# Moving the softmax's subtraction, its row sums and part of the score scaling from VectorE to ScalarE in a two-layer streaming-encoder kernel

## Chip, cores and metric

The kernel runs on the 8 cores of one Trainium2 chip, as one program with different inputs. The metric is the device time of the slowest core, in microseconds. Each core has TensorE (PE, matmuls), VectorE (DVE), ScalarE (ACT), GpSimd (POOL), and a queue (SP) from which most DMAs are issued. Each engine works through its own instructions in order and waits on semaphores where another engine's result is needed.

## What is computed

Two layers of one mixer block over 1024 tokens of width 1024. In a layer one projection of the normed input feeds four branches, each with a gate; their outputs are merged, projected and added to the input. The change touches only branch A, an attention over a window of 128 keys with 8 query heads, 2 key heads and a sink per head:

```python
s = jnp.einsum('bcqhgd,bckhd->bchgqk', qb, kb) * scale
s = jnp.where(valid, s, -jnp.inf)
m = jnp.maximum(jnp.max(s, axis=-1, keepdims=True), sink)
p = jnp.exp(s - m)
p = p / (jnp.sum(p, axis=-1, keepdims=True) + jnp.exp(sink - m))
o = jnp.einsum('bchgqk,bckhd->bcqhgd', p.astype(vb.dtype), vb)
```

## The kernel before

Each core owns 128 tokens (tile OWN) and computes again what it needs of the 128 before them (tile PREV), so that no core talks to another. In layer 0 nearly every projection is made for OWN and for the last 64 tokens of PREV; in layer 1 most are made for OWN alone.

The weights come as a stream of 98 "units" of 1 MB, four 128x512 tiles each. A unit goes through three engines. ScalarE casts it to the rounded high part `whi` (`split_hi`, line 637), VectorE makes the low part `wlo` as raw minus high (`split_lo`, through the helper on line 874), and TensorE multiplies with both (`unit`, line 485): first the high part's matmuls, which need `whi`, then the low part's, which need `wlo`. The high parts are made three units ahead of TensorE. A unit of layer 1 that is made for OWN alone is 12 matmuls of 512 columns; one of layer 0 is 20.

The order of all work is one list per layer (`steps_of`): units, and between them "jobs", which are small pieces of TensorE work (transposes, scores, pooling, probabilities by values). Every engine walks the same list and does its own part of each entry; so an engine that waits at one entry holds back all its later entries, its weight splits among them. Around the change the list of layer 1 is: `U`, `ZA` (units 0, 1), score job (kv 0 and 1), `ZB` 0, `ZB` 1, pool job 0, `ZD` 0, pool job 1, `ZD` 1, transposes of branch C ("turn C"), `MC0` 0, transposes of the probabilities ("probt 2"), `MC0` 1, "probt 3", `BC0`, `MC1` 0, and on. In layer 0 there are three key chunks instead of two, and two score jobs: the first, after `ZA`, holds chunks 1 and 2, the second, after `ZB` 0, holds chunk 3 alone.

At the step of a unit ScalarE first casts the unit that is three further on, then empties the panel that has just been finished (gates with Silu, merges with Sigmoid); at a job it copies the result out of PSUM. VectorE works on panels first and then makes the low part, also three units ahead.

Jobs use two PSUM banks in turn (`job_bank`, `JOB % 2`). Before job n TensorE waits until job n-2 has been taken out of the same bank (`job_taken`). So turn C waits for the copy of pool job 0, probt 2 for the copy of pool job 1, and probt 3 for turn C, whose last reader is VectorE's `make_lo`.

The softmax is in four places. VectorE scales the scores and adds the mask (line 1099), takes the maximum (line 979), and subtracts it from all scores with a broadcast (line 985, recorded under 874); `softmax_shift` then signals `shifted`. At step `ZB` 1 ScalarE takes the exponential of all scores in one instruction (line 859), then of the sinks, and signals `exped`. At step `ZD` 0 VectorE's `softmax_divide` sums the rows (line 994), adds the sinks, takes the reciprocal and multiplies.

Of the kernel before, what the change touches and what calls it, by code (L numbers as in the profile page):

```python
# [6 lines left out]
F32 = mybir.dt.float32  # L7
F32R = mybir.dt.float32r
ACT = mybir.ActivationFunctionType
AX = mybir.AxisListType  # L10
# [5 lines left out]
P = 128  # L16
# [69 lines left out]
def chunks_of(layer):  # L86

    return (1, 2, 3) if layer == 0 else (2, 3)
# [86 lines left out]
def hybrid_block(nc, x_own, x_prev, wstream, cols, rows, norm_cols, sgu_wt, pool_mix, rope, ident_in, bands, mask_in, conv_taps, to_waves, from_waves, out):  # L175
    ctx = ExitStack()
    with ctx:
        cursor = [(nc.sbuf_base + 31) // 32 * 32]

        def place(name, shape, dt=F32, at=None):  # L180
            n = 4
            for v in shape[1:]:
                n *= v
            if at is None:
                at = cursor[0]
                cursor[0] = at + (n + 31) // 32 * 32
                assert cursor[0] <= nc.sbuf_usable_end, (name, cursor[0], nc.sbuf_usable_end)
            return nc.alloc_sbuf_tensor_at(name, shape, dt, offset=at)

        def sem(name):  # L190
            return ctx.enter_context(nc.semaphore(name))

        def by_layer(name):
            return [sem(f"{name}{layer}") for layer in range(LAYERS)]
# [66 lines left out]
        rms = place("rms", [P, 2, 2])  # L261
        rstd = place("rstd", [P, 2])
        qk_ms = place("qk_ms", [P, 2, HEADS])
        stats = place("stats", [P, 2, 6])
        mv = place("mv", [P, 2, 2])
        vstd = place("vstd", [P, 2])
# [1 line left out]
        smax = place("smax", [P, 12])  # L268
        ssink = place("ssink", [P, 12])
        ssum = place("ssum", [P, 12], F32, at_smax)  # L270
        eps = place("eps", [P, 1])

        psum = ctx.enter_context(nc.psum_tensor("psum", [P, 8, W], F32))
# [20 lines left out]
        qk_squared, qk_summed, qk_root = by_layer("qk_squared"), by_layer("qk_summed"), by_layer("qk_root")  # L294
        rope_turned, qk_roped = by_layer("rope_turned"), by_layer("qk_roped")
        v_var, v_root, v_normed = by_layer("v_var"), by_layer("v_root"), by_layer("v_normed")
        shifted, exped, probs = by_layer("shifted"), by_layer("exped"), by_layer("probs")
        branch_made = by_layer("branch_made")
        wave_made = by_layer("wave_made")
# [31 lines left out]
        def done(L, *key):  # L331
            return job_done[JOB[L, key] % 2], JOB[L, key] // 2 + 1

        def job_sem(L, *key):
            return job_taken[JOB[L, key] % 2]

        def job_free(L, *key):
            return job_taken[JOB[L, key] % 2], JOB[L, key] // 2 + 1
# [288 lines left out]
        def _(act):  # L627
# [126 lines left out]
            def job(L, key):  # L754
                kind = key[0]
                bank = job_bank(L, *key)
                blocks = bank.rearrange("p (j q) -> p j q", j=WT)
                if kind == "turn" and key[1] in "AB":

                    act.wait_ge(turn_prod[L], prod_count(L, *key))  # L760
                    make_hi(L, key, prod_t)
                    return
                if kind in ("score", "wave", "conv"):
                    return
                act.wait_ge(*done(L, *key))
                if kind in ("h", "turn", "mix"):
                    make_hi(L, key, blocks)
                elif kind == "k":
                    k0 = tokens(L, PREV).start
                    nc.scalar.copy(k_t[:, k0:], bank[:, k0:2 * P]).then_inc(job_sem(L, *key), 1)  # L770
                elif kind == "q":
                    at = slice(2, 4) if key[1] == OWN else slice(0, 2)
                    for c in range(2):
                        op = nc.scalar.copy(q_t[:, at.start + c, :, :], blocks[:, :, c * CHUNK:(c + 1) * CHUNK])
                    op.then_inc(job_sem(L, *key), 1)
                elif kind == "taps":
                    if L:
                        act.wait_ge(wave_made[L - 1], 1)
                    nc.scalar.copy(taps_f[:, key[1], :], bank).then_inc(job_sem(L, *key), 1)
                elif kind == "sgu":  # L780
                    act.wait_ge(wave_made[L], 1)
                    for g in range(WT):
                        op = nc.scalar.activation(sg[:, key[1], g * P:(g + 1) * P], blocks[:, g, :], ACT.Identity,
                                                  bias=colb[:, L, C_SB + g:C_SB + g + 1])
                    op.then_inc(job_sem(L, *key), 1)
                elif kind == "pool":
                    n = pooled_tokens(L)
                    nc.scalar.copy(pooled[:, 2 * key[1]:2 * key[1] + 2, 0:n],
                                   bank[:, 0:2 * TOKENS].rearrange("p (g t) -> p g t", g=2)[:, :, 0:n]).then_inc(job_sem(L, *key), 1)
                elif kind == "probt":  # L790
                    i = chunks_of(L).index(key[1])
                    nc.scalar.copy(prob_t[:, i, :, :], blocks).then_inc(job_sem(L, *key), 1)
                elif kind == "pv":
                    c = key[1]
                    nc.scalar.copy(attn_t[:, :, c * CHUNK:(c + 1) * CHUNK],
                                   bank[:, 0:2 * P].rearrange("p (j q) -> p j q", j=WT)).then_inc(job_sem(L, *key), 1)
                elif kind == "poolmix":
                    n = pooled_tokens(L)
                    for e in range(2):
                        g = 2 * key[1] + e  # L800
                        op = nc.scalar.activation(pool_t[:, g, 0:n], bank[:, e * TOKENS:e * TOKENS + n], ACT.Copy,
                                                  scale=colb[:, L, C_PS + g:C_PS + g + 1])
                    op.then_inc(job_sem(L, *key), 1)
# [4 lines left out]
            for L in range(LAYERS):  # L808
                for kind, key in STEPS[L]:
# [44 lines left out]
                    if key == ("ZB", 1):  # L854

                        act.wait_ge(shifted[L], 1)
                        n = 4 * len(chunks_of(L))
                        scores = score[:].rearrange("p c g k -> p (c g) k")
                        nc.scalar.activation(scores[:, 0:n, :], scores[:, 0:n, :], ACT.Exp)
                        nc.scalar.activation(ssink[:, 0:n], ssink[:, 0:n], ACT.Exp).then_inc(exped[L], 1)  # L860
                    if i < units_in(name) - 1:
                        continue
# [9 lines left out]
        def _(dve):  # L872
            def tt(out_, a, b, op):
                return nc.vector.tensor_tensor(out_, a, b, op)  # L874
# [99 lines left out]
            def softmax_shift(L):  # L974

                n = 4 * len(chunks_of(L))
                scores = score[:].rearrange("p c g k -> p (c g) k")[:, 0:n, :]
                dve.drain()  # L978
                nc.vector.tensor_reduce(smax[:, 0:n], scores, AX.X, ALU.max)
                dve.drain()  # L980
                sinks = colb[:, L, C_SINK:C_SINK + 4]
                for c in range(len(chunks_of(L))):
                    tt(smax[:, 4 * c:4 * c + 4], smax[:, 4 * c:4 * c + 4], sinks, ALU.max)
                dve.drain()
                tt(scores, scores, smax[:, 0:n].unsqueeze(2).to_broadcast([P, n, P]), ALU.subtract)
                for c in range(len(chunks_of(L))):
                    op = tt(ssink[:, 4 * c:4 * c + 4], sinks, smax[:, 4 * c:4 * c + 4], ALU.subtract)
                op.then_inc(shifted[L], 1)

            def softmax_divide(L):  # L990
                n = 4 * len(chunks_of(L))
                scores = score[:].rearrange("p c g k -> p (c g) k")[:, 0:n, :]
                dve.wait_ge(exped[L], 1)
                nc.vector.tensor_reduce(ssum[:, 0:n], scores, AX.X, ALU.add)
                dve.drain()
                tt(ssum[:, 0:n], ssum[:, 0:n], ssink[:, 0:n], ALU.add)
                dve.drain()
                nc.vector.reciprocal(ssum[:, 0:n], ssum[:, 0:n])
                dve.drain()
                tt(scores, scores, ssum[:, 0:n].unsqueeze(2).to_broadcast([P, n, P]), ALU.mult).then_inc(probs[L], 1)  # L1000
# [72 lines left out]
            def job(L, key):  # L1073
# [18 lines left out]
                    make_lo(L, key, prod_t)  # L1092
                elif kind == "score":
                    i, kv = key[1:]
                    n = len(chunks_of(L)[2 * i:2 * i + 2])
                    dve.wait_ge(*done(L, *key))
                    at = slice(2 * kv, 2 * kv + 2)
                    for c in range(2 * i, 2 * i + n):
                        op = nc.vector.scalar_tensor_tensor(score[:, c, at, :], blocks[:, 2 * (c - 2 * i):2 * (c - 2 * i) + 2, :], SCALE,
                                                            masks[:, c + L, :].unsqueeze(1).to_broadcast([P, 2, P]), ALU.mult, ALU.add)  # L1100
                    op.then_inc(job_sem(L, *key), 1)
                    if 2 * i + n == len(chunks_of(L)) and kv:
                        softmax_shift(L)
                elif kind == "wave":
                    dve.wait_ge(*done(L, *key))
# [261 lines left out]
```

## Time and profile before

| | us |
|---|---|
| median of 3 runs | 453.99 (453.85 to 454.17) |
| the profiled execution, its own time | 453.73 |
| its span, from the first to the last instruction, core 1 | 451.9 |
| spans of the 8 cores | 450.0 to 451.9 |
| TensorE busy | 433.4 (96%) |
| VectorE busy | 357.1 (79%) |
| ScalarE busy | 305.2 (68%) |
| GpSimd busy | 69.9 (15%) |

The time is the slowest core's, and its span is the stretch from its first to its last instruction; 1.8 us of the time lie outside the span. Shares of busy time are averages over both layers. TensorE's granted clock is at its higher level throughout, and the records of a matmul are longer than the distance between two matmul starts, since they overlap; so what counts for TensorE is the start of each piece of work and the idle time in brackets, not the sum of durations. Likewise on ScalarE and VectorE the start of the next instruction lies before the end that the record of the one before gives.

### The profile page before, as it was taken

How to read it: one execution, taken by the hardware profiler on the slowest of the kernel's cores; microseconds unless marked ns; L12 is line 12 of the kernel's file. 1: busy time of each engine (PE TensorE's matmuls, PEld its weight loads, DVE VectorE, ACT ScalarE, POOL GpSimd, SP SyncE). 2: the span in 40 equal slices, each digit the busy share in tenths (PEclk: the TensorE clock that was granted, in tenths of full speed). 3: DMA queues.
4: the chain of work that ended last, by engine and by line, in shares of the span. 5: the costliest groups of instructions: out<-in, count | busy, mean ns of one | idle time of the engine just before them, and what ended most of it. 6: DMA issues, size and time to landing. Idle time of an engine off the chain costs nothing.

```text
span 451.9 us, 5383 instructions; the slowest of 8 cores (450.0 to 451.9 us)
## 1 busy us (share of the span) xinstructions
PE 433.4 (96%) x2012; PEld 347.0 (77%) x2012; DVE 357.1 (79%) x343; ACT 305.2 (68%) x338; POOL 69.9 (15%) x60
## 2 busy tenths in 40 slices
PE   0999999999999999999999999999999999999987
PEld 0788878888888777788888887885888877787765
DVE  0575499758896657689989779777999997899994
ACT  3677763685596657295756547878399897599650
POOL 2000400000000210507589000000000000222200
PEclk9999999999999999999999999999999999999999
DMA  7999975775555555469986657675589999999901
GB/s 183 344 335 280 339 251 186 219 270 215 192 186 198 220 185 200 149 226 289 312 268 241 227 190 260 212 271 186 199 281 327 344 309 312 290 311 338 350 10 46
DMA packets 16794, 110.17 MB, mean 244 GB/s; under 512 B 2114, under 2 KB 2498, under 8 KB 3968
## 3 DMA queue, kind: packets, MB, share of 16 engines
q1 hardware_dynamic: 16624, 108.45, 70.8%
q10 hardware_dynamic: 144, 1.38, 1.1%
q8 instruction: 16, 0.26, 0.2%
q14 instruction: 10, 0.08, 0.1%
HBM read 109.30 MB, written 0.52 MB: 243 GB/s over the span
## 4 chain that ended last, share of the span: by engine, by line
PE 71%; DVE 14%; DVEq 5%; issue 4%; ACT 3%; DMA 2%; SPq 0%; ACTq 0%
PE psum L485 64%; DVE wlo L874 8%; PE psum L493 3%; DMA xs<-x_prev 2%; ACT whi L637 1%; PE psum L603 1%; DVEq L1063 1%; DVE prod L874 1%; PE psum L532 1%; DVEq L1154 1%; PE psum L574 1%; DVEq L978 1%; DVE qk L874 1%; PE psum L584 1%; DVEq L920 1%
## 5 line engine op out<-in xcount | busy, mean ns | idle before, releaser
L874 DVE TENSOR_TENSOR wlo<-raw,whi 128x2048 fp32r<-128x2048 f32 x98 | 229.9, 2370 | 15.5 <-ACT whi L637 13.0
L637 ACT CAST whi<-raw 128x2048 fp32r<-128x2048 f32 x98 | 186.2, 1914 | 23.3 <-PE psum L485 14.6
L485 PE MATMUL psum<-whi,act_t 128*128 128x512 f32 (+1 forms) x752 | 186.4, 393 | 1.9 <-DVE act_t L874 1.6
L485 PEld LDWEIGHTS psum<-whi,act_t 128*128 128x128 f32 x752 | 136.6, 190 | 33.3 <-issue 6.9
L485 PE MATMUL psum<-wlo,act_t 128*128 128x512 f32 (+1 forms) x376 | 96.7, 384 | 1.1 <-DVE wlo L874 1.1
L485 PEld LDWEIGHTS psum<-wlo,act_t 128*128 128x128 f32 x376 | 68.7, 188 | 16.2 <-DVE wlo L874 2.7
L1197 POOL TENSOR_TENSOR mixed<-mixed,prod 128x512 f32<-128x512 f32 x8 | 20.4, 2545 | 163.5 <-DVE prod L874 162.9
L485 PE MATMUL psum<-whi,fold_t 128*128 128x512 f32 (+1 forms) x160 | 41.8, 384 | 0.0
L485 PE MATMUL psum<-wlo,fold_t 128*128 128x512 f32 (+1 forms) x160 | 41.8, 384 | 0.0
L485 PE MATMUL psum<-whi,branch_t 128*128 128x512 f32 x160 | 40.8, 401 | 0.0
L874 DVE TENSOR_TENSOR fold<-psum,fold_lo 64x512 f32<-64x512 f32 x28 | 19.4, 694 | 26.9 <-ACT fold_lo L658 26.5
L658 ACT COPY fold_lo<-psum 64x512 f32<-64x512 f32 x28 | 16.1, 576 | 35.1 <-PE psum L485 35.0
L485 PEld LDWEIGHTS psum<-whi,branch_t 128*128 128x128 f32 x160 | 29.5, 188 | 6.8 <-issue 1.0
L485 PEld LDWEIGHTS psum<-whi,fold_t 128*128 128x128 f32 x160 | 29.6, 188 | 6.1
L485 PEld LDWEIGHTS psum<-wlo,fold_t 128*128 128x128 f32 x160 | 29.6, 188 | 5.9
L485 PE MATMUL psum<-wlo,branch_t 128*128 128x512 f32 x96 | 24.6, 392 | 0.0
L1197 POOL TENSOR_TENSOR mixed<-fold,merge 64x512 f32<-64x512 f32 x2 | 4.7, 2327 | 113.5 <-DVE fold L874 113.5
L485 PEld LDWEIGHTS psum<-wlo,branch_t 128*128 128x128 f32 x96 | 17.9, 188 | 4.3 <-DVE wlo L874 0.6
L1197 POOL TENSOR_TENSOR fold<-fold,merge 64x512 f32<-64x512 f32 x4 | 13.5, 3369 | 37.1 <-DVE fold L874 37.1
L1197 POOL TENSOR_TENSOR turned<-ropes,rowb 128x32 f32<-128x32 f32 x32 | 16.4, 546 | 14.9 <-DMA ropes<-rope 14.9
L493 PE MATMUL psum<-ident,xs 128*128 128x128 f32 x32 | 5.8, 312 | 11.0 <-DMA xs<-x_own 7.1
L891 DVE SCALAR_TENSOR_TENSOR act_t<-psum,norm_g,act_t 128x128 fp32r<-128x128 f32 x24 | 6.7, 344 | 11.8 <-ACT act_t L646 11.8
(136 smaller groups left out, 327.7 us busy)
## 6 DMA issues: line engine op xcount, KB each, us to landing
raw<-wstream SPq DMA_DIRECT2D x98, 1024.0 KB, 6.6
rowb<-rows SPq DMA_DIRECT2D x1, 1344.0 KB, 17.9
rowb<-rows ACTq DMA_DIRECT2D x1, 1344.0 KB, 7.9
band<-bands SPq DMA_DIRECT2D x1, 640.0 KB, 10.4
xs<-x_own SPq DMA_DIRECT2D x2, 256.0 KB, 7.5
xs<-x_prev SPq DMA_DIRECT2D x2, 256.0 KB, 9.6
sguw<-sgu_wt SPq DMA_DIRECT2D x1, 512.0 KB, 15.5
mixw<-pool_mix SPq DMA_DIRECT2D x1, 512.0 KB, 11.2
```

The source lines that it names most:

```text
L485: mm = nc.tensor.matmul(panel_bank(L, name, t)[:, 0:width], side, weights[part][:, k, :], start=part == HI and kk == 0 and n == 0, stop=pa ...
L493: mm = nc.tensor.transpose(bank[:, j * P + rows.start:j * P + rows.stop], source[rows, j * P:(j + 1) * P], ident[rows, rows])
L532: mm = nc.tensor.matmul(bank, to_f[rows, t, key[1], :], glu[rows, t, :], start=t == OWN, stop=t == PREV)
L574: mm = nc.tensor.matmul(bank[at, 0:2 * P], v[:, c - 1, kv, :], prob_t[:, i, 2 * kv:2 * kv + 2, :].rearrange("p g q -> p (g q)"), start=Tru ...
L584: mm = nc.tensor.matmul(bank[:, e * TOKENS:e * TOKENS + n], mixw[:, L, g, :], pooled[:, g, 0:n], start=True, stop=True)
L603: mm = nc.tensor.matmul(bank, from_f[:, t, part, :], wave_f[:, part, :], start=part == RE, stop=part == IM)
L637: nc.scalar.copy(whi[:, u % HIS, :], raws[slot_of(u)][:]).then_inc(hi_made, 1)
L658: nc.scalar.copy(fold_lo[S, :], panel_bank(L, name, PREV)[0:CHUNK, :]).then_inc(lo_folded, 1)
L874: return nc.vector.tensor_tensor(out_, a, b, op)
L891: op = nc.vector.scalar_tensor_tensor(dst[:, j, LO, :], src[:, j, tokens(L, key[1])], norm_g[:, L, kk:kk + 1], dst[:, j, HI, :].bitcast(F3 ...
L920: dve.drain()
L1197: return nc.gpsimd.tensor_tensor(out_, a, b, op)
```

## The change

VectorE no longer subtracts the maximum from the scores and no longer sums the rows. It makes `nmax`, the negated maximum (12 or 8 columns), and ScalarE's exponential takes it as its bias; since a bias is one value for each partition, the one instruction over all scores becomes one for each block of 128 keys, 12 in layer 0 and 8 in layer 1. Each also writes its row sum into `ssum`. And the last chunk's scores, which need no mask, are scaled out of PSUM by ScalarE: two instructions of 128x256 in each layer (one for each kv). In layer 1 the same two PSUM banks hold the chunk that VectorE still masks, so ScalarE waits for a new semaphore `first_masked` before it scales and frees the bank; VectorE waits for ScalarE's two before it takes the maximum.

```diff
+        nmax = place("nmax", [P, 12], F32, at_stats)
...
-                if kind in ("score", "wave", "conv"):
+                if kind in ("wave", "conv") or (kind == "score" and key[1] != 1 - L):
                     return
                 act.wait_ge(*done(L, *key))
+                if kind == "score":
+                    at = slice(2 * key[2], 2 * key[2] + 2)
+                    if L:
+
+                        act.wait_ge(first_masked, key[2] + 1)
+                    nc.scalar.activation(score[:, 2 - L, at, :], blocks[:, 2 * L:2 * L + 2, :], ACT.Copy, scale=SCALE
+                                         ).then_inc(job_sem(L, *key), 1)
+                    return
...
                         act.wait_ge(shifted[L], 1)
                         n = 4 * len(chunks_of(L))
                         scores = score[:].rearrange("p c g k -> p (c g) k")
-                        nc.scalar.activation(scores[:, 0:n, :], scores[:, 0:n, :], ACT.Exp)
+
+                        for j in range(n):
+                            nc.scalar.activation(scores[:, j, :], scores[:, j, :], ACT.Exp, bias=nmax[:, j:j + 1],
+                                                 accum_out=ssum[:, j:j + 1])
                         nc.scalar.activation(ssink[:, 0:n], ssink[:, 0:n], ACT.Exp).then_inc(exped[L], 1)
...
+                for kv in range(2):
+                    dve.wait_ge(*job_free(L, "score", 1 - L, kv))
                 dve.drain()
                 nc.vector.tensor_reduce(smax[:, 0:n], scores, AX.X, ALU.max)
...
-                tt(scores, scores, smax[:, 0:n].unsqueeze(2).to_broadcast([P, n, P]), ALU.subtract)
+                nc.vector.tensor_scalar(nmax[:, 0:n], smax[:, 0:n], -1.0, None, ALU.mult)
...
                 dve.wait_ge(exped[L], 1)
-                nc.vector.tensor_reduce(ssum[:, 0:n], scores, AX.X, ALU.add)
-                dve.drain()
                 tt(ssum[:, 0:n], ssum[:, 0:n], ssink[:, 0:n], ALU.add)
...
-                    n = len(chunks_of(L)[2 * i:2 * i + 2])
-                    dve.wait_ge(*done(L, *key))
-                    at = slice(2 * kv, 2 * kv + 2)
-                    for c in range(2 * i, 2 * i + n):
-                        op = nc.vector.scalar_tensor_tensor(score[:, c, at, :], blocks[:, 2 * (c - 2 * i):2 * (c - 2 * i) + 2, :], SCALE,
-                                                            masks[:, c + L, :].unsqueeze(1).to_broadcast([P, 2, P]), ALU.mult, ALU.add)
-                    op.then_inc(job_sem(L, *key), 1)
-                    if 2 * i + n == len(chunks_of(L)) and kv:
+                    if i == 0:
+                        dve.wait_ge(*done(L, *key))
+                        at = slice(2 * kv, 2 * kv + 2)
+                        for c in range(2 - L):
+                            op = nc.vector.scalar_tensor_tensor(score[:, c, at, :], blocks[:, 2 * c:2 * c + 2, :], SCALE,
+                                                                masks[:, c + L, :].unsqueeze(1).to_broadcast([P, 2, P]), ALU.mult, ALU.add)
+                        op.then_inc(first_masked if L else job_sem(L, *key), 1)
+                    if i == 1 - L and kv:
                         softmax_shift(L)
```

## Rows read from the trace of the kernel before

**Rows 1.** Page, the chain that ended last: its share of the span by engine

```profile
PE 71%; DVE 14%; DVEq 5%; issue 4%; ACT 3%; DMA 2%; SPq 0%; ACTq 0%
```

**Rows 2.** Waits of TensorE after 12 us: who waited for whom; us, times, longest

```profile
PE psum L485 <- DVE act_t L874: 1.6, 1, 1.6
PE psum L485 <- DVE wlo L874: 1.1, 3, 0.6
PE psum L493 <- DVE branch_t L874: 0.7, 1, 0.7
```

**Rows 3.** Timeline of TensorE, layer 1: start, duration, line, operands, count [idle before <-releaser]

```profile
358.06 0.60 PE L493 MATMUL psum<-ident,branch 128*128 128x128 f32 x4
...
363.55 1.08 PE L485 MATMUL psum<-wlo,act_t 128*128 128x512 f32 x4
365.35 0.66 PE L493 MATMUL psum<-ident,score 128*128 128x128 f32 x4 [0.72 <-DVE branch_t L874]
```

**Rows 4.** Timeline of ScalarE, layer 1, around the exponential

```profile
345.81 1.94 ACT L637 CAST whi<-raw 128x2048 fp32r<-128x2048 f32 x1
348.34 1.92 ACT L637 CAST whi<-raw 128x2048 fp32r<-128x2048 f32 x1 [0.58 <-PE psum L485]
350.27 1.28 ACT L859 ACT_TABLE_LOAD   x1
352.97 1.06 ACT L859 ACTIVATE score<-score 128x1024 f32<-128x1024 f32 x1 [1.41 <-DVE ssink L874]
353.94 0.19 ACT L860 ACTIVATE ssink<-ssink 128x8 f32<-128x8 f32 x1
...
356.03 0.36 ACT L788 COPY pooled<-psum 128x256 f32<-128x256 f32 x1
356.28 1.92 ACT L637 CAST whi<-raw 128x2048 fp32r<-128x2048 f32 x1
```

**Rows 5.** Timeline of VectorE, layer 1, from the scores to turn C

```profile
341.85 6.69 DVE L874 TENSOR_TENSOR wlo<-raw,whi 128x2048 fp32r<-128x2048 f32 x3
348.45 1.42 DVE L1099 SCALAR_TENSOR_TENSOR score<-psum,masks 128x256 f32<-128x256 f32 x4
349.96 1.22 DVE L979 TENSOR_REDUCE smax<-score 128x8 f32<-128x1024 f32 x1
...
351.56 1.23 DVE L874 TENSOR_TENSOR score<-score,smax 128x1024 f32<-128x1024 f32 x1
...
352.85 4.49 DVE L874 TENSOR_TENSOR wlo<-raw,whi 128x2048 fp32r<-128x2048 f32 x2
357.25 1.22 DVE L994 TENSOR_REDUCE ssum<-score 128x8 f32<-128x1024 f32 x1
358.55 0.17 DVE L874 TENSOR_TENSOR ssum<-ssum,ssink 128x8 f32<-128x8 f32 x1
...
360.20 4.49 DVE L874 TENSOR_TENSOR wlo<-raw,whi 128x2048 fp32r<-128x2048 f32 x2
364.61 0.69 DVE L874 TENSOR_TENSOR branch_t<-psum,branch_t 128x512 fp32r<-128x512 f32 x1
```

**Rows 6.** Timeline of ScalarE, start of layer 1: squares with a row sum

```profile
283.33 0.63 ACT L683 ACTIVATE x_square<-xs 128x512 f32<-128x512 f32 x1
283.87 0.19 ACT L683 ACTIVATION_READ_ACCUMULATOR x_square<-xs 128x1 f32 x1
283.96 0.92 ACT L646 ACTIVATE fold_t<-psum,norm_g 128x64 fp32r<-128x64 f32 x4
```

**Rows 7.** Timeline of ScalarE, layer 0: eight 128x128 blocks with a bias column

```profile
95.24 2.17 ACT L783 ACTIVATE sg<-psum,colb 128x128 f32<-128x128 f32 x8 [0.35 <-issue]
```

**Rows 8.** Timeline of ScalarE, layer 0: the exponential and the next wait

```profile
122.64 1.49 ACT L859 ACTIVATE score<-score 128x1536 f32<-128x1536 f32 x1 [3.30 <-DVE ssink L874]
...
132.84 0.58 ACT L658 COPY fold_lo<-psum 64x512 f32<-64x512 f32 x1 [0.65 <-PE psum L485]
```

**Rows 9.** Timeline of VectorE, layer 1: a wait for TensorE after the softmax

```profile
389.93 0.69 DVE L874 TENSOR_TENSOR prod<-psum,merge 128x512 f32<-128x512 f32 x1 [0.84 <-PE psum L485]
```

More of the change, by code:

```diff
@@ L263, in hybrid_block @@
         qk_ms = place("qk_ms", [P, 2, HEADS])
+        at_stats = cursor[0]
         stats = place("stats", [P, 2, 6])
@@ L296, in hybrid_block @@
         v_var, v_root, v_normed = by_layer("v_var"), by_layer("v_root"), by_layer("v_normed")
+        first_masked = sem("first_masked")
         shifted, exped, probs = by_layer("shifted"), by_layer("exped"), by_layer("probs")
```

## The prediction

> **What bounds the kernel now.** I read the page first. Its chain of waits gives TensorE 71% of the span and VectorE 14% [rows 1], and its later part, from 305 us, runs mostly over VectorE's weight splits; taken by itself that says that VectorE bounds layer 1. I then read TensorE's own waits, because a chain that arrives at a busy engine follows that engine back however little was lost there. After 12 us TensorE waits for VectorE or ScalarE hardly at all, and nowhere between the start of layer 0 and its end [rows 2]. The only wait in reach of the softmax is 0.72 us at 365.35 us, before the probt 3 transposes of layer 1 [rows 3]: they need the bank of turn C, which VectorE frees. So layer 0 is TensorE's, and in layer 1 VectorE is late by just 0.72 us at the softmax. The timelines of ScalarE and VectorE there say how near they are to the edge: VectorE has no idle time from 341.85 to 365.30 [rows 5], ScalarE has 0.58 and 1.41 us, both ahead of the exponential, and none between it and the casts that follow [rows 4]. All engines are close to full, so the change is read as a shift of work onto an engine that has 2 us to spare there.
>
> **VectorE, layer 1.** Removed: two scalings of 128x256 (four take 1.42 us, so 0.33 us each), the subtraction (1.23 us) and the row sums (1.22 us), together some 3.1 us; added: `nmax`, 8 columns, bounded by the 0.17 us of the 8-column sum [rows 5]. The net is 2.9 us less. It does not change when VectorE reaches the scores, 348.45 us, as that is set by the three splits ahead of them.
>
> **ScalarE, layer 1, the hold.** At the score job ScalarE now waits for `first_masked`, behind VectorE's first masked instruction, which ends near 348.87 us. Before, it started the cast of `ZD` 1 at 345.81 us. Queued behind the wait are that cast, the cast of `MC0` 0, the table load and the exponential. Its two scalings then run at 348.92 and 349.25 us and the casts start at 349.53 us (a 128x256 copy out of PSUM is followed by the next instruction after 0.25 us, I take 0.28) [rows 4]. VectorE takes the maximum at 349.7 instead of 349.96 us, and signals `shifted` near 351.65 us, after 1.60 us for the maximum and the sinks' part and 0.35 us for `nmax` and `ssink`, instead of 352.85 us [rows 5]. ScalarE gets to the exponential later than that, so its wait of 1.41 us is gone. Of the 8.13 us from 345.81 to the `ssink` exponential at 353.94 us, 1.99 were idle and 0.97 the exponential, which leaves 5.17 us of casts and table load [rows 4]. It starts its first block at 349.53 + 5.17 = 354.70 us.
>
> **ScalarE, the blocks.** No row shows an exponential with a bias column and a row sum. Its parts: a squares instruction of 512 columns is followed by its read of the accumulator after 0.54 us, and that by the next instruction after 0.09 us [rows 6]; per column the two exponentials of the two layers differ by 0.42 us for 512 columns [rows 4, 8], so 128 columns take 0.54 - 0.31 = 0.23 us without a bias column. Eight 128x128 instructions with a bias column, from PSUM, take 2.17 us, or 0.26 us each [rows 7]. The low bound for a block is 0.26 us, a read that is hidden; the high one 0.23 + 0.19 + 0.18 = 0.60 us, for a read that takes its whole recorded 0.19 us and as much again before the next may start. I take 0.38: 0.29, a little over rows 7, whose blocks come from PSUM where the scores lie in SBUF, plus the 0.09 of rows 6. The `ssink` exponential is then at 354.70 + 8 x 0.38 = 357.74 us, 3.80 us later than before. In general the delay is d = 0.76 + 8b, b being the block's time.
>
> The Trainium skill, "ScalarE: Activation LUTs", section "What ACT_TABLE_LOAD costs", gives 280 ns plus 0.833 ns a column for an ACTIVATE with a pointer bias and an overlap of 93 ns; by it, as an estimate, a block without its read is 0.29 us, and with b from that alone the sum would be +1.1 us. Its slope agrees with 0.42 us for 512 columns [rows 4, 8].
>
> **What the delay meets.** ScalarE had no idle time after it, so pool job 0's copy ends 3.8 us later, at 360.2 instead of 356.39 us [rows 4], while TensorE comes to turn C on that bank at 358.06 us [rows 3]: a new wait of 2.1 us. The cast of `MC0` 1 ends at 362.0 instead of 358.20 us. VectorE, with its splits done at 351.65 + 4.4 = 356.1 us, waits for `exped` until 357.9 us, needs 1.65 us for the division (358.55 to 360.20) [rows 5], and then waits again for that cast, until 362.05 us. From there on its order is as before: 4.41 us to turn C's low part, 0.69 us for it, 0.05 us to TensorE [rows 3, 5]. So probt 3 starts at 367.2 instead of 365.35 us. The time lost is d - 1.95 = 8b - 1.19 = 1.85 us. TensorE's own path with the new wait at turn C gives less: 364.63 + 2.1 = 366.75 us, so the two don't add; the old 0.72 us is inside the new one.
>
> **After it.** ScalarE is then 3.8 us late and TensorE 1.85; ScalarE's other casts are three units ahead and it has idle time again from 372 us, so I take it that the 2 us are made up. VectorE waits 0.84 us for TensorE at 389.93 us [rows 9], so it is TensorE's lateness that everything behind carries to the end, and VectorE's head start, if there were one, is lost there. The cost of this part is 0; without that cover it would be up to 2 us.
>
> **Layer 0.** ScalarE does not wait for `first_masked` here. Its work grows by 0.56 + 12 x 0.38 - 1.39 = 3.7 us, against 3.30 us of waiting before the exponential [rows 8], of which the shorter way of VectorE (no 128x1536 subtraction) leaves a part usable; it ends some 1.0 us later, and at 132.84 us it waits 0.65 us for TensorE again [rows 8]. Units there have 20 matmuls against 12, and no engine holds TensorE up [rows 2]. I cost layer 0 at nothing; the cover is those idle times, and if it failed, the 1.0 us would be paid.
>
> **Sum.** +1.85 us for layer 1, 0 for layer 0, 453.73 + 1.8 = 455.5 us for the profiled execution. The median is 0.26 us above that, so 455.8 us.
>
> **Rivals.** (B) The blocks are nearly as cheap as one instruction: with b between 0.15 and 0.26 us the loss is 8b - 1.19, from 0 to 0.9 us, and the time 454.0 to 454.9. The blocks of rows 7 speak against it unless the read is free; the end at 0.26 us is not excluded.
> (C) The hold is not there or is harmless: then ScalarE has its 1.99 us of idle time for the extra 2.6 us, is 0.85 us late (d), turn C's low part is in time, and the 0.72 us of rows 3 goes: 453.3 us. That needs VectorE at the scores before 346 us, and rows 5 have it 2.6 us later.
> (D) VectorE bounds layer 1 as the chain says [rows 1], and its 2.9 us come off the path: 451.1 us, the other side. It decides if splits, not matmuls, pace layer 1, and TensorE's few waits hide stretched matmuls. Rows 2 speak against it, and the wait of rows 9, where a lead ends. The Trainium skill, "Perfetto Trace Analysis", section "Optimizing Scalar/DVE Operations", has this rule: where VectorE is saturated, moving work to ScalarE may pay. The same section says that grouping into larger operations helps a saturated engine, which is against twelve and eight blocks; rows 4 show ScalarE as full as VectorE behind the exponential.
> (E) The read-out costs its full time, b = 0.60: +3.6 us, or the lateness of ScalarE is not made up by 389 us and adds up to 2 us: 457.5 to 458.5 us.
>
> **How the numbers follow.** The forecast, +0.9 to +2.8 us (b from 0.26 to 0.50), has 0.60; B 0.15, C 0.09, D 0.08, E 0.08. A measurement of this kernel can tell about 0.2%, 0.9 us. Slower by more is the forecast and E, 0.68; within it B and C, 0.24; faster by more D, 0.08. The range goes from 453.2, which takes in C, to 457.0, the forecast's upper end and a little; D and E are left out.
>
> **What would show it.** Right: ScalarE idle until about 348.9 us at the score job of layer 1 with VectorE's mask as releaser; eight exponentials from about 354.7 us, 0.38 us apart; TensorE waiting some 2 us at turn C for ScalarE's pool copy; probt 3 near 367.2 us; layer 0 unchanged at TensorE. Wrong: blocks under 0.26 or over 0.5 us, a wait of TensorE in layer 0, the 0.72 us gone with no other wait in its place, or a lateness that shrinks or grows after 367 us.

## The result, and the profile after

| | before | after |
|---|---|---|
| median of 20 runs | 454.11 us | 456.11 us |
| ratio, 95% interval | | 1.004 (1.0033 to 1.0046) |
| VectorE busy (profiled execution) | 357.1 us | 350.7 us |
| ScalarE busy (profiled execution) | 305.2 us | 312.1 us |

The change costs 2.0 us; 455.8 us was forecast, with a range of 453.2 to 457.0. In four of the changed kernel's 20 runs, the profiled one among them, some cores were held at a lower clock over a long stretch, as also happens to the kernel before; the ratio leaves these four out (without them the median is 456.03 us, and the loss 1.9 us), and the rows below are those of cores 1 and 4 (spans 454.3 and 453.1 us), which were spared.

The waits of TensorE after 12 us, core 1 (who waited for whom; us, times, longest), answer to [rows 2]:

```profile
PE psum L496 <- ACT pooled L799: 2.0, 1, 2.0
PE psum L488 <- DVE act_t L888: 1.6, 1, 1.6
PE psum L488 <- DVE wlo L888: 1.0, 3, 0.6
```

There is one new wait, 2.0 us for ScalarE's copy of a pool job, and the 0.7 us for `branch_t` is off the list. The timeline of TensorE, core 1, answers to [rows 3]:

```profile
357.06 1.07 PE L488 MATMUL psum<-wlo,act_t 128*128 128x512 f32 x4
360.10 1.11 PE L496 MATMUL psum<-ident,branch 128*128 128x128 f32 x4 [1.98 <-ACT pooled L799]
360.87 3.31 PE L488 MATMUL psum<-whi,act_t 128*128 128x512 f32 x8
364.01 1.08 PE L488 MATMUL psum<-wlo,act_t 128*128 128x512 f32 x4
364.94 0.60 PE L496 MATMUL psum<-ident,score 128*128 128x128 f32 x4
...
368.12 0.60 PE L496 MATMUL psum<-ident,score 128*128 128x128 f32 x4
```

The wait stands at turn C, as forecast (2.1 us). But the eight matmuls behind it take 3.14 us from the first's start to the next group's (360.87 to 364.01), and the transposes of turn C are 0.77 us ahead of them, not 0.41. The busy time by stretch on core 1 says why (columns: PE, PEld, DVE, ACT, POOL, then the granted clock, DMA share, GB/s):

```profile
356.00:358.00 2.00, 2.00 (x10) 1.43 (x8) 0.23 (x2) 1.98 (x12) 0.00 (x0) 1.00 0.92 299
358.00:360.00 2.00, 0.12 (x1) 0.00 (x0) 1.43 (x2) 1.99 (x4) 0.00 (x0) 1.00 1.03 365
360.00:361.00 1.00, 0.90 (x5) 0.90 (x5) 0.00 (x0) 1.00 (x2) 0.00 (x0) 0.54 0.96 336
361.00:362.00 1.00, 1.00 (x5) 0.81 (x4) 0.12 (x1) 1.00 (x2) 0.00 (x0) 0.50 1.16 385
```

The granted clock falls from 1.00 to 0.50, that is from 2.4 to 1.2 GHz, behind the 2 us in which TensorE had nothing to do. Core 4 had the same wait and no such fall. Its timeline of TensorE:

```profile
359.88 0.66 PE L496 MATMUL psum<-ident,branch 128*128 128x128 f32 x4 [2.00 <-ACT pooled L799]
360.29 2.08 PE L488 MATMUL psum<-whi,act_t 128*128 128x512 f32 x8
362.21 1.08 PE L488 MATMUL psum<-wlo,act_t 128*128 128x512 f32 x4
363.13 0.60 PE L496 MATMUL psum<-ident,score 128*128 128x128 f32 x4
...
366.81 0.66 PE L496 MATMUL psum<-ident,score 128*128 128x128 f32 x4 [0.33 <-DVE branch_t L888]
```

From turn C to probt 2 core 4 takes 3.25 us and core 1 4.84, 1.59 more. From turn C to probt 3 it is 6.93 against 8.02 us: 0.50 of the 1.59 only takes the place of the time that core 4 loses to VectorE before probt 3, so the lower clock costs 1.09 us. Of the 128 core executions in the changed kernel's 16 other runs, 65 show a mean clock of 0.995 or 0.996 (mean span 453.6 us) and 63 one of 0.999 or 1.000 (453.0 us). At least two of the eight cores had it in each run. That the mean spans differ by 0.6 us and not by 1.09 is in line with when the cores arrive: in the profiled execution the five whose clock fell there came to the score job of layer 1 at 343.3 us in the mean, the three others at 343.9.

ScalarE's timeline, core 1, answers to [rows 4]:

```profile
345.15 0.71 ACT L702 ACTIVATE gates<-psum,rstd 128x512 f32<-128x512 f32 x1
348.87 0.71 ACT L774 ACTIVATE score<-psum 128x256 f32<-128x256 f32 x2 [3.01 <-DVE score L1114]
349.48 3.70 ACT L640 CAST whi<-raw 128x2048 fp32r<-128x2048 f32 x2
353.20 1.28 ACT L872 ACT_TABLE_LOAD   x1
354.49 0.40 ACT L872 ACTIVATE score<-score,nmax 128x128 f32<-128x128 f32 x1
354.80 0.18 ACT L872 ACTIVATION_READ_ACCUMULATOR score<-score,nmax 128x1 f32 x1
354.89 0.39 ACT L872 ACTIVATE score<-score,nmax 128x128 f32<-128x128 f32 x1
...
357.60 0.19 ACT L874 ACTIVATE ssink<-ssink 128x8 f32<-128x8 f32 x1
...
359.69 0.36 ACT L799 COPY pooled<-psum 128x256 f32<-128x256 f32 x1
359.94 1.91 ACT L640 CAST whi<-raw 128x2048 fp32r<-128x2048 f32 x1
```

The hold is 3.01 us, with VectorE's mask as releaser. The two casts that were queued behind it run at 349.48 us, the first block at 354.49, and the eight blocks take 3.11 us, 0.39 each: 0.31 to the read of the accumulator and 0.09 behind it. VectorE's timeline, core 1, answers to [rows 5]:

```profile
348.35 0.75 DVE L1114 SCALAR_TENSOR_TENSOR score<-psum,masks 128x256 f32<-128x256 f32 x2
349.75 1.22 DVE L996 TENSOR_REDUCE smax<-score 128x8 f32<-128x1024 f32 x1 [0.65 <-ACT score L774]
...
351.58 4.49 DVE L888 TENSOR_TENSOR wlo<-raw,whi 128x2048 fp32r<-128x2048 f32 x2
357.82 0.17 DVE L888 TENSOR_TENSOR ssum<-ssum,ssink 128x8 f32<-128x8 f32 x1 [1.75 <-ACT ssink L874]
...
361.88 4.50 DVE L888 TENSOR_TENSOR wlo<-raw,whi 128x2048 fp32r<-128x2048 f32 x2 [2.32 <-ACT whi L640]
366.29 0.68 DVE L888 TENSOR_TENSOR branch_t<-psum,branch_t 128x512 fp32r<-128x512 f32 x1
```

The 2.9 us that VectorE saves are spent in three waits for ScalarE, 4.72 us together. In layer 0 ScalarE's blocks end 1.2 us later. At the step of [rows 8] half of that is left (133.48 against 132.84 us, and no wait for TensorE), and at the copy of the probt transposes, where ScalarE waits for TensorE again, it is gone (138.77 against 138.87 us):

```profile
120.65 0.40 ACT L872 ACTIVATE score<-score,nmax 128x128 f32<-128x128 f32 x1
...
125.28 0.20 ACT L874 ACTIVATE ssink<-ssink 128x12 f32<-128x12 f32 x1
...
133.48 0.58 ACT L661 COPY fold_lo<-psum 64x512 f32<-64x512 f32 x1
...
138.77 1.07 ACT L803 COPY prob_t<-psum 128x512 f32<-128x512 f32 x2 [0.69 <-PE psum L496]
```

### The profile page after: what moved, and what is told of

Its sections match the earlier page's. It is cut to its first block, busy times and chain, and to the rows that moved or that the text cites. A ratio compares the mean times of both kernels' runs of the same rounds, so it can differ in the third digit from the quotient of the medians.

```text
span 460.5 us, 5421 instructions; the slowest of 8 cores (453.1 to 460.5 us)
## 1 busy us (share of the span) xinstructions
PE 444.1 (96%) x2012; PEld 358.2 (78%) x2012; DVE 350.7 (76%) x337; ACT 312.1 (68%) x380; POOL 68.5 (15%) x60
## 4 chain that ended last, share of the span: by engine, by line
PE 82%; DVE 7%; ACT 5%; issue 2%; DMA 2%; DVEq 1%; SPq 0%; ACTq 0%
PE psum L488 74%; DVE wlo L888 4%; PE psum L496 3%; ACT whi L640 2%; DMA xs<-x_prev 2%; PE psum L606 1%; PE psum L535 1%; PE psum L577 1%; ACT score L872 1%; PE psum L587 1%; DVE qk L888 1%; ACT L702 1%; DVE xs L888 0%; PE psum L530 0%; PE psum L524 0%
## 5 line engine op out<-in xcount | busy, mean ns | idle before, releaser
L488 PE MATMUL psum<-whi,act_t 128*128 128x512 f32 (+1 forms) x752 | 191.8, 402 | 0.4 <-DVE act_t L905 0.4
L488 PEld LDWEIGHTS psum<-whi,act_t 128*128 128x128 f32 x752 | 141.2, 196 | 32.2 <-issue 5.1
L488 PE MATMUL psum<-wlo,act_t 128*128 128x512 f32 (+1 forms) x376 | 99.0, 391 | 0.0
L488 PEld LDWEIGHTS psum<-wlo,act_t 128*128 128x128 f32 x376 | 71.3, 194 | 14.2
L488 PE MATMUL psum<-whi,branch_t 128*128 128x512 f32 x160 | 43.1, 418 | 0.0
L488 PEld LDWEIGHTS psum<-whi,branch_t 128*128 128x128 f32 x160 | 31.4, 200 | 7.0 <-issue 1.1
L488 PE MATMUL psum<-wlo,branch_t 128*128 128x512 f32 x96 | 25.6, 404 | 0.0
L488 PEld LDWEIGHTS psum<-wlo,branch_t 128*128 128x128 f32 x96 | 19.0, 198 | 3.9
L1212 POOL TENSOR_TENSOR turned<-ropes,rowb 128x32 f32<-128x32 f32 x32 | 15.1, 506 | 15.2 <-DMA ropes<-rope 15.2
```

Of the source, the lines that this page charges most:

```text
L488: mm = nc.tensor.matmul(panel_bank(L, name, t)[:, 0:width], side, weights[part][:, k, :], start=part == HI and kk == 0 and n == 0, stop=pa ...
L1212: return nc.gpsimd.tensor_tensor(out_, a, b, op)
```

## The experiments

The theory on trial is the forecast's: ScalarE is d later behind the exponential of layer 1; the kernel absorbs 1.67 us of it at turn C and 1.95 us at probt 3, and pays the rest. Rivals: the blocks alone, the hold alone, VectorE as the bound, something in layer 0. To compare traces without the scatter of the start-up I use two distances between starts on TensorE, equal on all cores of a kernel to within 0.07 us unless the clock fell: from the score job of layer 1 to probt 3 (in the kernel before 344.14 to 365.35 us, 21.21), and from probt 3 to the last transposes of `mixed` (74.50).

| kernel | score job to probt 3 | probt 3 to last mix | ratio to before, 95% interval |
|---|---|---|---|
| before | 21.21 | 74.50 | |
| after, core 1 / core 4 | 24.08 / 23.02 | 74.09 / 74.13 | 1.004 (1.0033 to 1.0046) |
| exponential's half | 20.33 | 74.13 | 0.9977 (0.9967 to 0.9987) |
| scaling's half | 21.13 | 74.12 | 0.9986 (0.9977 to 0.9995) |
| whole, scaling one step later | 21.20 | 74.15 | 0.9993 (0.9983 to 1.0002) |
| layer 0 alone | 21.21 | 74.12 | 0.9985 (0.9976 to 0.9994) |
| before + 2 copies | 21.24 | 74.49 | 1.0000 (0.9991 to 1.0009) |
| before + 3 copies | 22.07 | 74.51 | 1.0014 (1.0005 to 1.0023) |
| before + 4 copies, core 1 / core 7 | 24.14 / 23.02 | 74.45 / 74.51 | 1.0052 (1.0038 to 1.0066) |
| whole, pool copy first | 23.00 | 74.13 | 1.0030 (1.0018 to 1.0042) |
| exponential in both, scaling in layer 0 | 20.34 | 74.50 | 0.9973 (0.9963 to 0.9983) |
| the same + 3 memsets | 20.35 | 74.12 | 0.9973 (0.9963 to 0.9982) |
| before + 12 memsets | 21.21 | 74.16 | 0.9996 (0.9987 to 1.0005) |

### The exponential's half alone

```diff
-                if kind in ("wave", "conv") or (kind == "score" and key[1] != 1 - L):
+                if kind in ("score", "wave", "conv"):
                     return
...
-                for kv in range(2):
-                    dve.wait_ge(*job_free(L, "score", 1 - L, kv))
```

VectorE's scaling is that of the kernel before; the blocks stay.

> Only the exponential's half of the change, in both layers: ScalarE subtracts the maximum and gives the row sums, block by block; VectorE scales all scores as before, so there is no hold and ScalarE scales nothing. Theory (ScalarE's lateness d, of which layer 1 absorbs 1.95 us at the probt 3 transposes and 1.67 us at turn C): shifted comes at 351.9 us of layer 1, ScalarE is waiting for it, eight blocks of 0.39 us end 1.2 us later than the one exponential did (353.94), so d is 1.2 us, no new wait at turn C, and the 0.72 us wait before probt 3 goes: 0.7 us faster than before, ratio 0.998 to 0.999. Rival 1 (the blocks are what costs): d above 1.95 us and a ratio of 1.003 to 1.004. Rival 2 (VectorE paces layer 1): over 2 us faster, ratio below 0.996.

It is faster (0.9977): 0.88 us come off before probt 3 and 0.37 behind it, and 0.28 are lost in layer 0. ScalarE's timeline, core 5:

```profile
352.47 0.40 ACT L863 ACTIVATE score<-score,nmax 128x128 f32<-128x128 f32 x1 [0.35 <-DVE ssink L879]
...
355.56 0.19 ACT L865 ACTIVATE ssink<-ssink 128x8 f32<-128x8 f32 x1
```

Its score job starts 0.56 us later than that of the kernel before, so in that kernel's time `ssink` is at 355.0 us and d is 1.06. The 0.72 us before probt 3 is gone (20.33 us, 0.88 less). Both rivals fall: blocks cost nothing as long as d stays under the limits, and VectorE's shorter work brings no more than the wait that was there. One thing was not expected: TensorE waits 0.21 us for VectorE at the first probt of layer 0, which with the start of its group costs 0.28 us against the kernel before. The full change has no such wait, so there the scaling's half does help in layer 0.

### The scaling's half alone

```diff
-                        for j in range(n):
-                            nc.scalar.activation(scores[:, j, :], scores[:, j, :], ACT.Exp, bias=nmax[:, j:j + 1],
-                                                 accum_out=ssum[:, j:j + 1])
+                        nc.scalar.activation(scores[:, 0:n, :], scores[:, 0:n, :], ACT.Exp)
```

Subtraction and row sums are VectorE's again; the hold stays.

> Only the scaling's half, in both layers: ScalarE scales the last chunk's scores, with the hold behind VectorE's mask in layer 1; subtraction, one exponential and row sums are as before. Theory: the exponential of layer 1 starts at 354.7 instead of 352.97 us, d is 1.7 us, just inside the 1.95 us; turn C waits up to 0.1 us; the 0.72 us before probt 3 shrinks to about 0.5: ratio 0.999 to 1.001. Rival 1 (the hold is what costs, whatever follows it): ratio 1.003 or more. Rival 2 (VectorE's 0.66 us less counts in full): ratio 0.998.

ScalarE's timeline, core 2:

```profile
349.12 0.72 ACT L774 ACTIVATE score<-psum 128x256 f32<-128x256 f32 x2 [3.00 <-DVE score L1113]
...
354.75 1.06 ACT L870 ACTIVATE score<-score 128x1024 f32<-128x1024 f32 x1
```

The hold is there in full and costs nothing by itself: 21.13 us, 0.08 less than before. The ratio of 0.9986 does not exclude rival 2's 0.998, but the distances do: most of the gain is 0.38 us behind probt 3, which the last two experiments are about. So neither half is slow, and only together do they pass the limits: d is 1.1 us from the one and 1.7 from the other, and 3.8 us from both. That is 1 us more than the sum, since in the exponential's half the blocks start 1.06 us earlier than the one exponential did (352.47 - 0.56 = 351.91 against 352.97 us), and behind the hold ScalarE comes too late for that.

### The whole change, with the scaling one step later

```diff
+                if kind == "score" and L and not late_score:
+                    return
...
+                    if L and key == ("ZB", 0):
+                        for kv in range(2):
+                            job(L, ("score", 0, kv), True)
```

> The whole change, but in layer 1 ScalarE scales the scores one step later, after its cast at step ZB 0, so that this cast is not queued behind the hold. Theory: the cast runs from 345.8 us as before, the hold shrinks from 3.0 to about 1.2 us, the first block starts near 352.6 us, d is 1.9 us, turn C waits 0.2 us or so in place of 2.0, no fall of the clock: within 0.1% of the kernel before, and 0.4% faster than the changed one. Rival 1 (the blocks and not the cast behind the hold cost): as slow as the changed kernel, 1.004. Rival 2 (VectorE's shorter path counts): faster than before by 0.7 us or more.

The timelines of ScalarE and, below it, of TensorE, core 7:

```profile
345.88 1.92 ACT L640 CAST whi<-raw 128x2048 fp32r<-128x2048 f32 x1
349.03 0.72 ACT L776 ACTIVATE score<-psum 128x256 f32<-128x256 f32 x2 [1.23 <-DVE score L1119]
```

```profile
358.46 0.66 PE L496 MATMUL psum<-ident,branch 128*128 128x128 f32 x4 [0.19 <-ACT pooled L801]
...
365.39 0.66 PE L496 MATMUL psum<-ident,score 128*128 128x128 f32 x4 [0.33 <-DVE branch_t L893]
```

All of the work is done by the same engines as in the changed kernel; one cast has moved ahead of the hold. The hold shrinks to 1.23 us and the distance to probt 3 is 21.20 us. Rival 1 falls by the ratio (0.9993), rival 2 by the distance (0.01 us less than before). So the change loses its time by the cast that was queued behind ScalarE's wait, together with the blocks: without the one (here) or the other (the scaling's half) layer 1 up to probt 3 is no slower than before.

### Layer 0 alone

Layer 1 keeps VectorE's subtraction, sums and scaling and the one exponential (`if L:` around each).

> The whole change in layer 0, layer 1 as before. Theory: ScalarE ends its blocks 1.3 us later in layer 0 and makes it up before 139 us, TensorE waits nowhere: ratio 1.000, within 0.05%. Rival: part of the 2.0 us comes from layer 0 (a wait too short to see, or later DMA): ratio 1.001 or more.

The interval excludes 1.000: this kernel is faster, by 0.7 us as the ratio has it. The rival, a loss in layer 0, falls, and so does my 1.000. Layer 1 up to probt 3 is unchanged (21.21 us); what is new is 74.12 us behind it, 0.38 less, in code that was not touched. The last two experiments are about that.

### Lateness without the change

```diff
                         nc.scalar.activation(scores[:, 0:n, :], scores[:, 0:n, :], ACT.Exp)
+                        for spare in (fold, taps_f, vn, sg) if L else ():
+                            nc.scalar.activation(spare[:], glu[:], ACT.Copy)
```

This is the kernel before, with two, three (`fold, taps_f, vn`) or four copies added.

> The same with two copies, d is 1.9 us. Theory (layer 1 absorbs 1.95 us at probt 3 and 1.67 at turn C): turn C waits 0.3 us, the 0.72 us before probt 3 shrinks by as much, no fall of the clock, ratio 0.999 to 1.001. Rival (every microsecond of ScalarE's lateness counts): half of the loss of four copies, ratio 1.002 to 1.003.

> The kernel before with three copies behind the exponential of layer 1, d is 2.9 us. Theory (loss is d less 1.95 us, turn C waits d less 1.67): turn C waits 1.1 to 1.2 us, probt 3 starts 0.9 us later, and as TensorE has waited 1.5 us elsewhere without a fall of its granted clock, none here: ratio 1.002 (two copies gave 1.000, four 1.0052). Rival (the clock falls after any wait at turn C): 1.003 or more, with cores under 0.997.

> The kernel before, with four copies of 128x1024 to tiles that are not in use, added on ScalarE behind the exponential of layer 1 (0.97 us each, as the exponential of that size): d is 3.9 us and nothing else of the change is there. Theory (the loss is ScalarE's lateness alone): turn C waits 2.2 us, probt 3 starts 1.9 us later, and where TensorE's granted clock falls behind that wait, as on half of the cores of the changed kernel, 1 us more: ratio 1.004 to 1.006. Rival (the loss needs the change itself: the bias column, the row sums, the score banks taken by ScalarE): ratio under 1.002.

A copy takes 0.95 us from start to start. The distances to probt 3 grow by 0.03, 0.86 and 1.81 us (2.93 where the clock fell) for a d of 1.9, 2.85 and 3.8 us: nothing up to the limit, then one for one. The three rivals fall. Four copies give the same wait and the same fall as the change (24 of 40 core executions). Their ratio is 1.0052 and not 1.004 in part because they keep the 74.5 us behind probt 3, where the change has 74.1. Core 1 of that kernel, TensorE's timeline:

```profile
359.59 0.66 PE L493 MATMUL psum<-ident,branch 128*128 128x128 f32 x4 [2.02 <-ACT pooled L788]
360.00 2.97 PE L485 MATMUL psum<-whi,act_t 128*128 128x512 f32 x8
```

Three copies make TensorE wait 1.06 us at turn C (core 5), and all eight clocks of the profiled execution are 1.0. The loss needs nothing of the change but ScalarE's lateness.

### The pool job's copy ahead of the exponentials

```diff
+                        if L and key == ("pool", 0):
+                            continue
...
                     if key == ("ZB", 1):
+                        if L:
+                            job(L, ("pool", 0))
```

> The whole change, but in layer 1 ScalarE copies pool job 0 out ahead of the exponentials instead of behind them, so that turn C's bank is free in time. Theory (two limits, of which the path over the cast of MC0 1 and VectorE's splits is the later): the wait of 2.0 us at turn C goes, and a wait of about 2.2 us stands before probt 3 instead, which starts 1.8 us later than in the kernel before. Whether the granted clock falls behind that wait as it does behind turn C is open: without it 1.0 us less than the changed kernel (ratio 1.003 to the kernel before) on most cores; with it as slow. Rival (the bank of turn C is the bound): no new wait before probt 3, within 0.1% of the kernel before.

TensorE's timeline, core 2:

```profile
358.30 0.60 PE L496 MATMUL psum<-ident,branch 128*128 128x128 f32 x4
...
362.51 0.66 PE L496 MATMUL psum<-ident,score 128*128 128x128 f32 x4 [0.85 <-ACT pooled L799]
...
367.37 0.66 PE L496 MATMUL psum<-ident,score 128*128 128x128 f32 x4 [1.46 <-DVE branch_t L892]
```

Turn C no longer waits, and probt 3 is as late as on core 4 of the changed kernel (23.00 and 23.02 us): the two limits are separate, as the forecast had them. I had expected one wait of 2.2 us; it is two, of 0.85 us for pool job 1's copy at probt 2 and of 1.46 us at probt 3. With the idle time in two pieces no core's clock fell (0.999 or more on all cores in all six runs). The ratio is 1.0030 against 1.004; the intervals overlap, so the times alone do not show that this kernel is faster than the changed one. What the distances show is 1.1 us less than on the changed kernel's cores whose clock fell (23.00 against 24.08 us).

### The version that the halves point to

The exponential's half in both layers, the scaling's half in layer 0 alone (`first_masked` and its wait are not needed).

> What the halves point to: the exponential's half in both layers, the scaling's half in layer 0 alone. Theory: layer 1 as with the exponential's half alone (probt 3 0.9 us earlier against turn C), layer 0 without that kernel's 0.3 us before the first probt, and the 0.37 us that VectorE gains near 394 us in every variant so far: 1.2 us faster than before, ratio 0.997. Rival: the scaling of layer 0 brings nothing, ratio as exp_part, 0.9977 or above.

452.65 against 453.69 us; it beats both kernels. TensorE has no wait between the score job and probt 3, and none at the first probt of layer 0: from layer 0's first score job to it are 27.99 us, against 28.33 with the exponential's half alone. So the scaling of layer 0 brings 0.34 us there, which the ratios, 0.9973 and 0.9977, cannot tell apart. The last part was expected wrongly: probt 3 to the last mix took 74.50 us here, not 74.13. VectorE's timelines show where, first the kernel before, then this one (both core 1):

```profile
394.13 0.69 DVE L874 TENSOR_TENSOR prod_t<-pool_t,psum 128x512 f32<-128x512 f32 x1 [0.45 <-issue]
```

```profile
392.43 0.69 DVE L884 TENSOR_TENSOR prod_t<-pool_t,psum 128x512 f32<-128x512 f32 x1
...
397.64 2.29 DVE L884 TENSOR_TENSOR wlo<-raw,whi 128x2048 fp32r<-128x2048 f32 x1 [0.94 <-ACT whi L639]
```

The kernel before idles 0.45 us with no releaser. This one does not idle there, but some instructions further on waits 0.94 us for a cast, where the other kernels wait 0.58 or 0.59. In the kernels with 74.09 to 74.17 us neither place has more than the usual wait. The pause does not go by the time either: with four copies it stands at the same instruction as in the kernel before, at 396.37 us on core 1 instead of 394.13.

### Where VectorE's instruction stream stands

```diff
                 dve.wait_ge(exped[L], 1)
+                for j in range(0 if L else 12):
+                    nc.vector.memset(stats[:, j // 6, j % 6:j % 6 + 1], 0.0)
```

Twelve on the kernel before, three on the version just shown.

> The kernel before with twelve one-column memsets added on VectorE in layer 0, where it has idle time. It is to explain 0.37 us between probt 3 and the last mix transposes of layer 1, which every kernel with fewer VectorE instructions ahead of it lost against the kernel before, layer 0's change alone among them (74.13 us against 74.50), and which goes with an idle 0.45 us of VectorE at 394.13 us that no releaser explains. Theory (it comes from where VectorE's instruction stream stands at that point): the pause moves twelve instructions back, to the wait for TensorE at 389.9 us, and 0.37 us goes: ratio 0.999, although work was added. Rival (it comes from less work on VectorE or a shift in time): 74.50 us and a ratio of 1.000.

> The kernel with the exponential's half in both layers and the scaling's in layer 0, with three one-column memsets added on VectorE in layer 0. Without them VectorE starts a split 0.37 us after ScalarE's cast is ready, at 397.6 us. Theory: the pause moves three instructions back, to the 0.69 us wait for turn B's high part, and is hidden: probt 3 to the last mix transposes in 74.13 instead of 74.50 us, ratio to the kernel before 0.9965. Rival: 74.50 us, ratio 0.9973 as without them.

With work added and nothing removed, both have 74.16 and 74.12 us. Core 1 of the version with three memsets, VectorE's timeline:

```profile
391.89 0.69 DVE L884 TENSOR_TENSOR prod_t<-pool_t,psum 128x512 f32<-128x512 f32 x1
...
396.75 2.29 DVE L884 TENSOR_TENSOR wlo<-raw,whi 128x2048 fp32r<-128x2048 f32 x1 [0.59 <-ACT whi L639]
```

So some 0.35 us hang on how many instructions stand ahead of this point on VectorE, not on their work. The times alone can't show it: 0.9996 for the padded kernel before is within the interval (it also lost 0.15 us in layer 0, from the score job to the first probt), and the other two kernels have the same ratio, 0.9973, with medians of 452.65 and 452.06 us, where 0.9965 was expected for the second. What makes the pause was not tried; that it moves with the count is all that the traces show.

## Why the prediction was right, and where it was not

**What bounds the kernel.** Right. The exponential's half takes 2.3 us off VectorE in layer 1 and brings 0.88 us up to probt 3, the 0.72 us of waiting and the start behind it, and that only as ScalarE is in time. Rival D, read from the chain of waits [rows 1], is refuted by it; rival C's gain is what the exponential's half shows. The Trainium skill, "Perfetto Trace Analysis", section "Optimizing Scalar/DVE Operations", says that moving work to ScalarE may pay where VectorE is saturated. Here it did for the exponential's half (0.9977) and did not for the whole (1.004).

**The hold and d.** Right: ScalarE's scaling at 348.87 us, forecast 348.92; blocks of 0.39 us against 0.38; `ssink` at 357.60 us on core 1, whose stage is 0.10 us early, so d is 3.76 us against 3.80. The Trainium skill, "ScalarE: Activation LUTs", section "What ACT_TABLE_LOAD costs", has 280 ns and 0.833 ns a column for an ACTIVATE with a pointer bias, 0.387 us for 128 columns, and the rows agree (0.39 us as one's duration). The estimate of 0.29 us a block that the prediction makes from it agrees too with the 0.30 to 0.31 us up to the read of the accumulator; it has no term for the read, 0.09 us a block, 0.7 us in the sum.

**Turn C and probt 3.** The waits were right: 1.98 us at turn C for 2.1, and a distance to probt 3 grown by 1.81 us where the clock held, for 1.85. The runs with copies show the limit and the slope. The step that failed, on half of the cores, is that TensorE's own path with the new wait at turn C gives less than the path over VectorE, "364.63 + 2.1 = 366.75 us". It held on core 4. With the clock at 1.2 GHz behind that wait the path over TensorE is 1.6 us longer and becomes the later one: probt 3 at 368.12 us on core 1, with VectorE's low part ready at 366.97. The forecast had no term for a fall of the clock, though it put 2 us of idle time where there had been none. The kernel before has an idle 1.55 us before its last units and keeps the clock; behind 2.0 us it fell on half of the cores.

**After it.** Right as far as it went: ScalarE waits for TensorE again at 377.77 us and VectorE at 381.75 us, and nothing of ScalarE's further 2 us is paid. Not foreseen were the 0.37 us that the pause on VectorE gives back: the lateness shrinks by them after 367 us, which the forecast had put among the signs of its being wrong.

**Layer 0.** At nothing, and TensorE loses nothing there, though ScalarE is late for longer than forecast: the wait at 132.84 us, named as the cover, is gone, and only the next one, at 138.77 us, ends the lateness. With the exponential's half alone 0.28 us are lost, which the forecast did not see, since it looked at the whole alone.

**The sum.** 1.85 us of forecast against 2.0 us measured agree partly by luck: the fall of the clock, 1.1 us on half of the cores, and the pause, 0.4 us the other way, are both absent from the forecast. On core 1 the distances add up to +2.87 to probt 3, -0.41 behind it, and -0.13 in layer 0 and between, +2.33 us; on core 4 to +1.81, -0.37 and -0.15, +1.3 us. The slowest core, which sets the time, is mostly one whose clock fell.

## What to carry to other kernels

Work that is moved to an in-order engine costs what is queued behind its new wait: here moving one cast ahead of the wait gave back the whole loss with every instruction still in place. When two engines are both close to full, find for each how late it may be at every place where someone takes its result, and add up the lateness of all parts of a change against that; two halves that are each no slower can lose together, and by more than the sum of their latenesses. And if a change makes TensorE idle in one stretch where it did not, price the stretch at the lower clock too; here the clock held where the idle time was in two pieces.

## What was not expected of the hardware

TensorE's granted clock fell from 1.00 to 0.50 behind a single idle stretch of 1.98 us on core 1 and stayed at 1.00 behind 2.00 us on core 4, in the same execution of the same program; 1.46, 1.55 and 1.06 us were followed by no fall on the cores read. The fall cost 1.09 us and affected 65 of 128 core executions. Why one core's clock falls and another's does not was not tested.

An exponential of 128x128 with a bias column and a row sum is 0.39 us from start to start, against 0.12 us for each 128 columns within one instruction of 1024 [rows 4].

VectorE has a pause of about 0.35 us in layer 1 that no releaser explains, and whose place moves with the number of instructions ahead of it; twelve memsets of one column in layer 0 took it off the path.
